# Moving token transposes and router products behind the last output product, and putting unread transposes into two waits of TensorE

## The diff under test

The transposes of chunks 0 to 5 and the router products of chunks 0 to 3 no longer stand between the output products of the single chunks; they follow the last of them. After the fold 18 transposes of the identity matrix are put in, and 9 more after the position products. They write to 128 columns of PSUM bank 6, and nothing reads what they leave there. `tr` is the helper for a transpose on TensorE.

```diff
                             shift_products()
                         if ch == 3:
                             fold(1, 0, 128, lbb.rearrange("p g n -> p (g n)"))
-                        if ch >= 2:
-                            x_transposes(ch - 2)
-                        if ch == 6:
-                            router_products(range(4))
+                    for ch in range(6):
+                        x_transposes(ch)
+                    router_products(range(4))
                     x_transposes(6)
                     pe.wait_ge(*nth(pool_done, POOL_SQ, l))
                     square_sums(0, True)
...
                     x_transposes(7).then_inc(x2_mm, 1)
                     fold(2, 1, 256, lpart)
 
+                    def keep_busy(n):
+
+                        for _ in range(n):
+                            tr(ps[:, 6, 0:P], ident, ident)
+
+                    keep_busy(18)
                     pe.wait_ge(*nth(msk_v, 1, l))
                     mm(ps[:, 1, 64:96], ustrict, msk[:, 0, :], start=True, stop=True)
...
                     mm(ps[:, 1, 128:160], ones, msk[:, 1, :], start=False, stop=True).then_inc(pos_mm, 1)
+                    keep_busy(9)
```

## What the kernel has to compute

```python
def _merge(h, o_mla, o_lru, o_diff, p):
    ...
    return merged @ p['w_out']

def _moe(h, p):
    t = h.reshape(b * n, d)
    logits = (t @ p['router_w'] + p['router_b']).astype(jnp.float32)
    top_v, top_i = lax.top_k(logits, TOP_K)
    w_top = jax.nn.softmax(top_v, axis=-1)
    ...
    def expert(acc, e):
        gu = t @ w1 + b1
        gate = jnp.minimum(gu[:, :D_EXPERT], SWIGLU_LIMIT)
        up = jnp.clip(gu[:, D_EXPERT:], -SWIGLU_LIMIT, SWIGLU_LIMIT)
        act = (up + 1.0) * (gate * jax.nn.sigmoid(SWIGLU_ALPHA * gate))
        return acc + ce[:, None] * (act @ w2 + b2), None
```

## Baseline

| | before |
|---|---|
| time, median of 3 runs | 1645.7 us (1644.02 to 1647.08) |
| profiled execution: time, span | 1647.82 us, 1646.0 us |
| PE busy | 1508.4 us (92%) |
| DVE, ACT, POOL busy | 567.3, 252.2, 31.7 us |
| chain that ended last, by engine | PE 74%, DMA 15%, DVE 6%, SP queue 3% |
| mean granted TensorE clock | 0.956 |
| HBM traffic | 545.21 MB read, 333 GB/s over the span |

### Profiler output for the unedited kernel

How to read it: one execution, slowest core, us unless ns; L and a number is a source line. 1 busy time by engine, 2 the same in 40 slices (tenths; PEclk the granted TensorE clock), 3 DMA queues, 4 the chain that set the end, 5 groups by cost and what they waited for, 6 DMA issues and landing times.

```text
span 1646.0 us, 19838 instructions
## 1 busy us (share of the span) xinstructions
PE 1508.4 (92%) x8048; PEld 886.4 (54%) x8048; DVE 567.3 (34%) x1463; ACT 252.2 (15%) x567; POOL 31.7 (2%) x30
## 2 busy tenths in 40 slices
PE   6999999989999989686899999999899999897878
PEld 2755788774454434242348567887744544343333
DVE  2368335435521112010144782363446112111112
ACT  2044122121000001000030442220200000000001
POOL 0000010020000000000000000100200000000000
PEclk7999999989999989798999999999899999999989
DMA  9743714787999999999996447228789999999995
GB/s 395 267 170 147 311 60 185 289 350 319 390 431 430 430 431 429 431 431 426 426 427 246 163 153 307 90 116 348 323 342 390 432 429 430 431 430 430 431 425 248
DMA packets 55914, 548.91 MB, mean 333 GB/s; under 512 B 13576, under 2 KB 14600, under 8 KB 21008
## 3 DMA queue, kind: packets, MB, share of 16 engines
q1 hardware_dynamic: 46416, 543.11, 79.2%
q10 hardware_dynamic: 9408, 4.53, 1.0%
HBM read 545.21 MB, written 2.42 MB: 333 GB/s over the span
## 4 chain that ended last, share of the span: by engine, by line
PE 74%; DMA 15%; DVE 6%; SPq 3%; issue 1%; ACT 0%; ACTq 0%; DVEq 0%
PE ps L782 19%; PE ps L1019 14%; PE ps L1049 10%; DMA arena<-exp_w_dram 8%; PE ps L743 7%; DMA ring<-exp_w_dram 5%; PE ps L960 5%; PE ps L1060 4%; PE ps L749 3%; PE ps L653 2%; SPq L484 2%; DMA ring<-front_dram 1%; PE ps L719 1%; PE ps L968 1%; PE ps L714 1%; PE ps L680 1%
## 5 line engine op out<-in xcount | busy, mean ns | idle before, releaser
L1019 PE MATMUL ps<-ring,arena 128*32 128x512 f32 (+2 forms) x1216 | 297.1, 628 | 41.9 <-DMA arena<-exp_w_dram 26.0
L1019 PE MATMUL ps<-arena 128*64 128x512 f32 (+1 forms) x896 | 231.9, 615 | 12.4 <-DMA ring<-exp_w_dram 12.4
L1019 PEld LDWEIGHTS ps<-ring,arena 128*32 128x32 f32 (+2 forms) x1216 | 90.4, 132 | 202.5 <-issue 194.6
L782 PE MATMUL ps<-hT,ring 128*128 128x256 f32 x768 | 171.4, 379 | 0.0
L1049 PE MATMUL ps<-ring,arena 128*32 128x512 f32 (+1 forms) x704 | 146.4, 622 | 16.8 <-DMA ring<-exp_w_dram 16.8
L782 PEld LDWEIGHTS ps<-hT,ring 128*128 128x128 f32 x768 | 144.1, 190 | 19.4 <-issue 1.0
L782 PE MATMUL ps<-arena,ring 128*128 128x256 f32 x640 | 147.0, 381 | 2.9 <-ACT arena L1243 1.6
L960 PE MATMUL ps<-arena,hT 128*128 128x128 f32 x896 | 120.6, 292 | 14.5 <-DVE arena L1755 14.5
L960 PEld LDWEIGHTS ps<-arena,hT 128*128 128x128 f32 x896 | 113.3, 205 | 35.7 <-DVE arena L1755 18.3
L782 PEld LDWEIGHTS ps<-arena,ring 128*128 128x128 f32 x640 | 117.8, 190 | 19.3 <-issue 2.7
L1019 PEld LDWEIGHTS ps<-arena 128*64 128x64 f32 (+1 forms) x896 | 67.5, 128 | 106.8 <-issue 106.8
(11 more groups left out here) (294 smaller groups left out, 1387.8 us busy)
## 6 DMA issues: line engine op xcount, KB each, us to landing
ring<-exp_w_dram SPq DMA_DIRECT2D x104, 2048.0 KB, 22.9
arena<-exp_w_dram SPq DMA_DIRECT2D x63, 2048.0 KB, 22.9
ring<-front_dram SPq DMA_DIRECT2D x58, 2048.0 KB, 10.3
arena<-exp_w_dram SPq DMA_DIRECT2D x24, 1024.0 KB, 29.1
ring<-exp_w_dram SPq DMA_DIRECT2D x16, 1024.0 KB, 13.7
ring<-exp_w_dram SPq DMA_DIRECT2D x24, 512.0 KB, 15.0
arena<-exp_w_dram SPq DMA_DIRECT2D x8, 512.0 KB, 29.5
ring<-front_dram SPq DMA_DIRECT2D x2, 1152.0 KB, 20.7
```

Source lines behind the costliest of these rows:

```text
L782: last = mm(out, slot[:, k, cols], src[:, k, :], start=k == 0, stop=k == nk - 1)
L1019: last = mm(ps[c, h, :], xTg[:, 4 * part + k, c], w[i][k][:, h * 512:(h + 1) * 512], start=False, stop=True, skip_group_check=True)
```

## Expected

The prediction took a serial TensorE-VectorE chain, with TensorE at half clock, as the limit where the change acts. 0.4 + 1.1 + 2.1 = 3.6 us a layer, about 7 for two, less about 1, gave 1639.5 us (1636 to 1644.3).

## On the chip

About level: a run takes 0.28% less time than it did.

| | before | after |
|---|---|---|
| median of 18 runs | 1646.72 us (1642.16 to 1648.89) | 1642.15 us (1638.94 to 1645.0) |
| ratio | | 0.9972 (95%: 0.9965 to 0.9979) |
| profiled execution: time, span | 1647.82, 1646.0 us | 1642.18, 1640.4 us |
| PE busy | 1508.4 us | 1510.2 us |
| mean granted TensorE clock | 0.956 | 0.963 |

The change is faster by 0.28%, which is 4.6 us (3.5 to 5.8 us from the interval). The lines of the kernel shift by up to six behind the change: the gather is L960 before and L966 after.

The account below looks back on a forecast made before the run.

Parts of the forecast that it names:

- The move gains the 0.37 us wait for the last square: Square sums: the moved transposes and router products cover the 0.37 us wait, which leaves the chain; the rest cancels.
- The fills cost nothing in the chain: Selection wait and the next: 18 unread transposes (2.0 us) fit in 2.67 us, nine (1.0 us) in 1.33, at full clock.
- the overrun that the forecast named as the way to a slower kernel: Selection wait: clock falls before the 18, they take 3.9 us, overrun by 1.2, gather stays slow; about 1647.5 us.
- Position products 1.1 us, gather 2.1 us, together with the move 3.6 us a layer: Clock held at 1.00: position products 2.34 to about 1.2 us, first gather 5.85 to 3.7; the move adds 0.4.
- It lasts to the end, as the weight stream moves forward with it: After the gather: weight stream waits for buffers TensorE frees, so it moves forward whole and the gain, about 7 us, lasts.
- Off for a clock that may still fall: about 1 us: Square sums, router products and fold ahead of the 18 transposes: thin work may drop the clock; about 1 us deducted.
- the forecast's sum: Both layers: 3.6 us saved in each, about 7 us for two, before about 1 us is taken off.

## Looking back

### Why the prediction was right in its mechanism, and which terms it mis-sized

The main cause of the measured 4.6 us is the clock. Unread transposes in the wait for the selection keep TensorE's granted clock at 1.00, where it was 0.50, and so the first gather of each layer takes 3.85 us instead of 5.85 and 5.61, and the position products in front of it about 1.3 us instead of 2.35. With the unread transposes alone the kernel gained 3.0 us (1.5 to 4.4); with the move of the transposes and router products alone it gained nothing that can be told from noise (ratio 0.9998, 0.9988 to 1.0007). The Trainium skill says in "TensorE: Matmul & The Clock Gate", under "What's actually happening", that the throttled state is the default and that activity releases it; the traces agree, with a fall to 0.50 at the first wait in all four layers (of two kernels) that leave it empty, and 1.00 throughout in seven of the eight layers (of four kernels) that fill it.

Point by point:

- *The move gains the 0.37 us wait for the last square.* Sized about right: with the move alone the way to the position products was 0.54 and 0.55 us shorter. Alone that is too little to be told in the time. Beside the fills it counts: with the fills alone the way to the products behind the second gather was 0.82 us longer than with the change in layer 0 and 0.56 in layer 1.
- *The fills cost nothing in the chain.* True in the changed kernel: the 18 took 2.16 us and 0.70 us of the wait was left. With the fills alone the clock fell in layer 0 soon after they began, they took 3.5 us and held up the position products by 0.70 us; even so the gather behind them ran at full speed, so the overrun that the forecast named as the way to a slower kernel cost less than the gather gave.
- *Position products 1.1 us, gather 2.1 us, together with the move 3.6 us a layer.* Measured up to the end of the first gather: 3.13 us in layer 0 and 2.91 in layer 1, so this term was 1.2 us too large over both layers. The parts in layer 0 are 0.51 us ahead of the position products, 1.04 in them and 2.00 in the gather, less 0.42 us between the two that the forecast lacked: a VectorE subtraction on 8 columns took 0.58 us there instead of 0.17. Layer 1 loses the same 0.4 us, and its gather gave only 1.76 us, as it had been at 5.61 us before.
- *It lasts to the end, as the weight stream moves forward with it.* Shown up to the end of the layers: the lead behind the second gather, 1.49 us in layer 0 and 2.93 in layer 1, was 1.90 and 3.16 us at the last expert products. With a third fill, of 17 unread transposes ahead of the second gather, the same leads were 3.13 and 4.55, then 3.54 and 4.72 us, and the time was 7.4 us (5.3 to 9.7) under that of the kernel before.
- *Off for a clock that may still fall: about 1 us.* This term was too small, and it was looked for in the wrong place, at the thin work ahead of the fill. In the changed kernel the clock fell one step later, after the empty wait of 2.2 us before the second gather: the first 24 matmuls there took 4.57 us instead of 2.94, so 1.63 us of the 3.13 were given back in layer 0. Layer 1 lost nothing more, since its second gather had been slow before too (4.16 us for 24). Filling that wait as well brought 2.94 us in both layers and the ratio from 0.9972 to 0.9955, which is about the 7 us that the forecast's sum had before its deduction. That the deduction came within 0.6 us of the loss is in part luck, since the loss had another place.

So 1639.5 us was forecast and 1642.15 us measured, inside the range. That the runs of before gave a median of 1646.72 us rather than 1645.7 is a part of the gap between the two figures.

What stays open is when the clock falls. With the first wait left empty it fell in all four layers, between 0.2 us before the wait began and 1.3 us into it, so in one layer at least it was not the wait itself, but the small products and short waits ahead of it, that brought it down; how the fill undoes that is not shown. Nor is it shown why an empty wait of about 2.2 us costs the clock in one kernel and not in another. In the profiled executions the second gather behind such a wait was slow (4.18 to 4.57 us) in all six layers of the three kernels whose first gather had run at full clock and whose second wait was empty, and fast (2.94 us) in three of the four layers whose first gather had been slow. That is a pattern of ten cases, not a shown cause. Near the start of layer 1 TensorE idles for 2.2 us too, in every kernel, ahead of 64 products that no edit touches: they took 18.32 us in the kernel before, and 19.83 to 21.17 us in the five others, each with a stretch at 0.50. The same products in layer 0, ahead of all edits, took between 18.32 and 20.73 us, so this much changes from one execution to the next, and the 1.51 us that the changed kernel's trace gives back there cannot be put down to the change.

### What to carry to other kernels

Where a chain alternates between TensorE and another engine, price TensorE's part at the clock that the profile grants there, not at the full one, and fill a wait with work that nothing reads only as far as the shortest wait allows. When one wait has been filled, look at the next empty one in the chain: the clock may fall there instead, and a gain that has been shown locally can be given back in part within 25 us. Compare the traces from a common mark inside the kernel, since a difference of 2 us from the start can pass for an effect.

### What the runs showed of the hardware

VectorE's subtraction of 1 on 8 columns, behind the position products, took 0.58 us in the changed kernel and 0.17 us before. The timelines of GpSimd and VectorE after the change and then with the move alone (start, duration, engine, line):

```profile
357.77 4.97 POOL L610 TENSOR_TENSOR hT<-hT,arena 128x512 f32<-128x512 f32 x4 [6.30 <-ACT hT L1299]
...
362.19 0.58 DVE L1752 TENSOR_SCALAR arena<-arena 128x8 f32<-128x8 f32 x1
```

```profile
357.71 4.93 POOL L610 TENSOR_TENSOR hT<-hT,arena 128x512 f32<-128x512 f32 x4 [6.30 <-ACT hT L1292]
...
363.13 0.17 DVE L1745 TENSOR_SCALAR arena<-arena 128x8 f32<-128x8 f32 x1
```

After the change GpSimd's four additions end at 357.77 + 4.97 = 362.74 us, and the subtraction that began at 362.19 ends at 362.77. With the move alone it begins after GpSimd's end (362.64) and takes 0.17 us. In all twelve layers of the six profiles it took 0.57 or 0.58 us when it began before GpSimd's end and 0.17 us when after. The Trainium skill states in "SBUF — State Buffer", under "Who interferes with whom", that GpSimd and a VectorE instruction in a two-port mode (`tensor_scalar` can enter one) lock each other out of a shared pair of ports for a whole instruction; the rows agree with such a lock. So an operation brought forward can run into an engine that it used to come after, and 0.4 us of a 3.5 us gain went that way.

At the second gather of the changed kernel the clock fell not in the empty wait but after it: it was still 1.00 in the 2.2 us of the wait, and 0.75 in the mean of the 6.7 us of work behind. It fell to 0.50 about 0.7 us after that work began and rose again before its end, with TensorE busy throughout.
